# Head norms and V transposes between the input projection's units in block 2, units in another order, position rows copied later

## The diff under test

The 18 units come in the order 0 to 5, 14 to 17, 6 to 13, and the weight stream is packed to match. On TensorE the five head sums stand before units 3 to 7 in layer 0, and the five V transposes before units 8 to 12 in both layers, all in banks 6 and 7, one buffer. ScalarE and VectorE do their parts after the take or split of a unit. Where `m.loop` ran over units, the code is unrolled. The bias_rows transfer is issued after the units that block 2's layer 0 projection needs. Loads of ScalarE's Ln table are placed by hand in block 2.

```diff
+V_CHUNKS = [5] + list(range(14, IN2))
+IN_ORDER = list(range(6)) + list(range(14, IN2)) + list(range(6, 14))
...
-            before_scores = (MIX_IN + SPLIT_AHEAD + RAW_SLOTS) // RAW_SLOTS
+            before_scores = (DEPTH * UNITS_1 + IN2 + SPLIT_AHEAD + RAW_SLOTS) // RAW_SLOTS
             stream_in(1, before_scores)
             sp.dma_start(bias_rows, ...)
...
# TensorE
+            def v_to_tokens(n, c):
+                if n:
+                    m.add("vtr")
+                    pe.wait_ge(vt_ready, m.at("vtr"))
+                for b in range(6):
+                    last = nc.tensor.transpose(FLAT[:, 6 * T + b * P:6 * T + (b + 1) * P], U2[:, c, b * P:(b + 1) * P], IDENT[:])
+                last.then_inc(vt_done, 1)
+
+            def head_squares_summed(c):
+                m.add("hsq")
+                pe.wait_ge(hsq_ready, m.at("hsq"))
+                if c:
+                    pe.wait_ge(root_row, c)
+                for c0, c1 in ((0, T), (T, TA)):
+                    last = nc.tensor.matmul(FLAT[:, 6 * T + c0:6 * T + c1], HEAD_ONES, SQ[:, c % 2, c0:c1], start=True, stop=True)
+                last.then_inc(head_sum, 1)
...
-                chunk2(H2HI, H2LO, full, ready=True)
-                chunk2(H2HI, H2LO, full)
-                chunks2(2, H2HI, H2LO, full)
-                chunks2(2, H2HI, H2LO, True)
-                chunks2(4, H2HI, H2LO, full)
-                chunks2(8, H2HI, H2LO, True)
+                for t, c in enumerate(IN_ORDER):
+                    if l == 0 and 3 <= t < 8:
+                        head_squares_summed(t - 3)
+                    if 8 <= t < 13:
+                        if l == 0 and t == 8:
+                            pe.wait_ge(root_row, 5)
+                        v_to_tokens(t - 8, V_CHUNKS[t - 8])
+                    chunk2(H2HI, H2LO, full or c in (4, 5) or c >= 10, ready=t == 0)
                 sets_idle()
-                if l == 0:
-                    for c in range(5):
-                        m.add("hsq")
-                        pe.wait_ge(hsq_ready, m.at("hsq"))
-                        if c >= 2:
-                            pe.wait_ge(root_row, c - 1)
-                        for c0, c1 in ((0, T), (T, TA)):
-                            o = (4 + c % 2 * 2) * T
-                            last = nc.tensor.matmul(FLAT[:, o + c0:o + c1], HEAD_ONES, SQ[:, c % 2, c0:c1], start=True, stop=True)
-                        last.then_inc(head_sum, 1)
-                    v_to_tokens([5] + list(range(14, 18)))
...
# ScalarE
-                for c in range(2):
-                    take2(U2[:, c, :].unsqueeze(1), True)
-                with m.loop(act, (IN2 - 2) // 4, units=4, use0=2, use1=2, **QUAD) as i:
-                    for c in range(4):
-                        take2(U2[:, bass.ds(4 * i + c + 2, 1), :], True)
+                for t, c in enumerate(IN_ORDER):
+                    take2(U2[:, c, :].unsqueeze(1), True)
+                    if l == 0 and 3 <= t < 8:
+                        head_root(t - 3)
+                    if l == 0 and t < 5:
+                        head_squares(t)
+                    if 8 <= t < 13:
+                        v_to_tokens(V_CHUNKS[t - 8])
...
                 n2 = TA if full else T
+                act.preload_act_table(ACT.Ln)
                 squares(of_y2, n2)
                 root(n2)
+                act.preload_act_table(ACT.Ln)
                 squares_x(full, True)
...
+                act.preload_act_table(ACT.Ln)
                 squares_summed(of_y3, n2)
                 root(n2, summed=True)
+                if l == 0:
+                    act.preload_act_table(ACT.Ln)
...
# VectorE
-                for c in range(IN2):
+                for t, c in enumerate(IN_ORDER):
                     split_low()
+                    if l == 0 and 4 <= t < 9:
+                        h = t - 4
+                        dve.wait_ge(root_row, h + 1)
+                        STT(U2[:, h, :], U2[:, h, :], QKG[:, 3 + h:4 + h], TMP[:, h % 2, :], ALU.mult, ALU.mult).then_inc(head_normed, 1)
+                        dve.drain()
+                        turn(h)
```

More of the change, by code:

```diff
@@ L854, in _ @@
                 sum_squares(TA)
-                chunk2(H2HI, H2LO, full, ready=True)
-                chunk2(H2HI, H2LO, full)
-                chunks2(2, H2HI, H2LO, full)
-                chunks2(2, H2HI, H2LO, True)
-                chunks2(4, H2HI, H2LO, full)
-                chunks2(8, H2HI, H2LO, True)
+                for t, c in enumerate(IN_ORDER):
[6 more added lines that the diff above has]
+                    chunk2(H2HI, H2LO, full or c in (4, 5) or c >= 10, ready=t == 0)
                 sets_idle()
+                m.add("vtr")
+                pe.wait_ge(vt_ready, m.at("vtr"))
+                m.add("vs")
+                pe.wait_ge(v_staged, m.at("vs"))
                 if l == 0:
-                    for c in range(5):
-                        m.add("hsq")
-                        pe.wait_ge(hsq_ready, m.at("hsq"))
-                        if c >= 2:
-                            pe.wait_ge(root_row, c - 1)
-                        for c0, c1 in ((0, T), (T, TA)):
-                            o = (4 + c % 2 * 2) * T
-                            last = nc.tensor.matmul(FLAT[:, o + c0:o + c1], HEAD_ONES, SQ[:, c % 2, c0:c1], start=True, stop=True)
-                        last.then_inc(head_sum, 1)
-                    v_to_tokens([5] + list(range(14, 18)))
-                    m.add("vs")
-                    pe.wait_ge(v_staged, m.at("vs"))
                     with m.loop(pe, 4, qks=1, exp=12, sc=12, ptl=12, lo=6):
@@ L1375, in first_heads, with v_to_tokens, head_squares, head_root @@
                     heads(1, full, masked, bass.ds(j, 1), ((FIRST["qh"], U2[:, bass.ds(j + 1, 1), :]),), sink)
[L1377 to L1381, removed]
+            def v_to_tokens(c):
+                m.add("vt")
+                act.wait_ge(vt_done, m.at("vt"))
+                A(U2[:, c, :], FLAT[:, 6 * T:6 * T + TA], ACT.Copy).then_inc(vt_ready, 1)
+            def head_squares(c):
+                if c >= 2:
+                    act.wait_ge(head_sum, c - 1)
+                act.drain()
+                A(SQ[:, c % 2, :], U2[:, c, :], ACT.Square, scale=HD ** -0.5).then_inc(hsq_ready, 1)
+            def head_root(c):
+                act.wait_ge(head_sum, c + 1)
+                if c >= 2:
+                    act.wait_ge(head_normed, c - 1)
+                inverse_root(TMP[:, c % 2, :], FLAT[:, 6 * T:6 * T + TA]).then_inc(root_row, 1)
             for l in range(DEPTH):
@@ L1395, in _ @@
                     act.dma_start(CMASK[:], band[:, BW:BW + HD]).then_inc(in2, 16)
-                for c in range(2):
+                for t, c in enumerate(IN_ORDER):
                     take2(U2[:, c, :].unsqueeze(1), True)
-                with m.loop(act, (IN2 - 2) // 4, units=4, use0=2, use1=2, **QUAD) as i:
-                    for c in range(4):
-                        take2(U2[:, bass.ds(4 * i + c + 2, 1), :], True)
-                if l == 0:
[L1403 to L1415, removed]
+                    if l == 0 and 3 <= t < 8:
[4 more added lines that the diff above has]
+                        v_to_tokens(V_CHUNKS[t - 8])
+                if l == 0:
                     first_heads(True, False)
+                    m.add("roped")
+                    act.wait_ge(roped, m.at("roped", DEPTH * 2 * QKV))
                     high_parts(second_qk(0), qk_high)
@@ L2107, in _ @@
                 use = {0: m.n["use0"], 1: m.n["use1"]}
-                for c in range(IN2):
+                for t, c in enumerate(IN_ORDER):
                     split_low()
+                    if l == 0 and 4 <= t < 9:
[4 more added lines that the diff above has]
+                        turn(h)
                     if c in (range(5) if l else range(6, 14)):
-                        m.n[f"use{c % 2}"] = use[c % 2] + c // 2 + 1
-                        dve.wait_ge(taken[c % 2], m.at(f"use{c % 2}", 1))
+                        m.n[f"use{t % 2}"] = use[t % 2] + t // 2 + 1
+                        dve.wait_ge(taken[t % 2], m.at(f"use{t % 2}", 1))
                         turn(c)
+                    if t == (4 if l else 8):
+                        dve.drain().then_inc(roped, 1)
                 for p in range(2):
@@ L2118, in _ @@
                 if l == 0:
[L2120 to L2124, removed]
                     dve.drain().then_inc(roped, 1)
@@ L2133, in _ @@
                 else:
-                    dve.drain().then_inc(roped, 1)
                     first_qkv()
@@ L2253 @@
     for l in range(DEPTH):
-        units += list(chunks(a["w_in_2"][l][:, order])) + list(chunks(a["w_out_2"][l][rows]))
+        w_in = chunks(a["w_in_2"][l][:, order])
+        units += [w_in[c] for c in IN_ORDER] + list(chunks(a["w_out_2"][l][rows]))
         up, down = chunks(a["w_mlp_in_2"][l]), chunks(a["w_mlp_out_2"][l])
```

## The program it belongs to

```python
# layer 0 (even_mixer), for x (512 tokens) and ctx (256 tokens)
qa, ka, va, qb, kb, vb = split(h @ w_in)
qa, ka = rms_norm(qa, qk_g[0]), rms_norm(ka, qk_g[1])     # per head, 64 wide
qa, ka, qb, kb = apply_axial_rope(...)                    # x tokens only
o_a = gqa_attend(qa, ka, va)
o_b = diff_attend(qb, kb, vb, lam)
out = concat(o_a, o_b) @ w_out
# layer 1 (odd_mixer): no head norms, rope on qc and kc alone
o_c = windowed_attend(qc, kc, vc, ...)
o_d = neighborhood_attend(qd, kd, vd, ..., rpb)           # rpb: bias by relative position
```

## Where the time went without the edit

| what | value |
|---|---|
| median of 3 runs | 4348.33 us (4346.35 to 4352.66) |
| the profiled execution's own time | 4349.23 us |
| its span | 4347.4 us |
| TensorE matmul busy | 3881.6 us (89%) |
| VectorE / ScalarE busy | 2204.2 us (51%) / 1662.0 us (38%) |
| mean granted TensorE clock | 0.925 of full speed |
| unit of the input projection, one to the next | 8.4 us |
| last matmul of the projection ends, layer 0 / layer 1 | 2278.4 / 3526.1 us |
| one head sum at full clock (8 matmul records of two sums: 2.82 us) | 1.4 us |
| six transposes of one value chunk at full clock / at half | 0.85 / 1.54 us |
| one rotation of a chunk on VectorE | 2.9 us |
| bias_rows transfer, issued at 224.4 us | 4762.5 KB, 56.8 us to landing |

### Profiler output for the unedited kernel

One profiled execution on the slowest core, in us unless ns is written; L12 is line 12 of the kernel. 1 busy time (PEld: TensorE's weight loads), 2 busy tenths in 40 slices (PEclk: granted clock), 3 DMA queues, 4 the chain that ended last, 5 costly groups with the idle time before them and its releaser, 6 DMA issues.

```text
span 4347.4 us, 52378 instructions
## 1 busy us (share of the span) xinstructions
PE 3881.6 (89%) x18218; PEld 3150.1 (72%) x18218; DVE 2204.2 (51%) x3735; ACT 1662.0 (38%) x2456; POOL 53.2 (1%) x104
## 2 busy tenths in 40 slices
PE   7989978998999988999797767799998887788997
PEld 5878866876878866878585655688887676676885
DVE  4634457777643456777435554533323436645333
ACT  3333444323233344332426654422222336553222
POOL 0000000000000000001000000000000000000000
PEclk9999999999999999999897867999999987789998
DMA  3262313454221322446110000111111110112222
GB/s 117 90 99 83 107 63 112 143 168 146 92 76 56 107 97 73 143 135 215 51 63 5 0 0 7 37 63 63 62 63 53 63 34 0 26 41 65 95 92 72
DMA packets 117851, 334.42 MB, mean 77 GB/s; under 512 B 38127, under 2 KB 38895, under 8 KB 117103
## 3 DMA queue, kind: packets, MB, share of 16 engines
q1 hardware_dynamic: 83087, 269.06, 19.9%
q0 software_dynamic: 14400, 52.44, 3.8%
q10 hardware_dynamic: 20256, 11.53, 1.0%
HBM read 330.89 MB, written 6.97 MB: 78 GB/s over the span
## 4 chain that ended last, share of the span: by engine, by line
PE 75%; DVE 11%; ACT 6%; issue 3%; DVEq 2%; DMA 2%; ACTq 1%; SPq 0%
PE PS L374 12%; PE PS L376 11%; PE PS L375 11%; PE PS L724 10%; PE PS L727 10%; PE PS L725 10%; PE PS L761 2%; PE PS L781 2%; PE PS L755 2%; PE PS L424 1%; PE PS L512 1%; DMA RAW<-in_stream 1%; DVE PTL L1999 1%; DVE PB L1478 1%; PE PS L521 1%
## 5 line engine op out<-in xcount | busy, mean ns | idle before, releaser
L1488 DVE TENSOR_TENSOR WL<-RAW,WH 128x1024 fp32r<-128x1024 f32 x494 | 604.3, 1223 | 575.2 <-ACT WH L939 571.4
L939 ACT ACTIVATE WH<-RAW 128x1024 fp32r<-128x1024 f32 x494 | 521.3, 1055 | 705.9 <-PE PS L727 368.3
L374 PE MATMUL PS<-HHI,WH 128*128 128x512 f32 x1632 | 659.0, 404 | 53.7 <-DVE HLO L1525 36.7
L376 PE MATMUL PS<-HHI,WL 128*128 128x512 f32 x1632 | 646.0, 396 | 0.0
L375 PE MATMUL PS<-HLO,WH 128*128 128x512 f32 x1632 | 645.6, 396 | 0.0
L724 PE MATMUL PS<-H2HI,WH 128*128 128x512 f32 x1472 | 530.0, 360 | 46.0 <-DVE H2LO L1938 34.7
L725 PE MATMUL PS<-H2LO,WH 128*128 128x512 f32 x1472 | 499.9, 355 | 0.0
L727 PE MATMUL PS<-H2HI,WL 128*128 128x512 f32 x1472 | 436.2, 356 | 0.0
L374 PEld LDWEIGHTS PS<-HHI,WH 128*128 128x128 f32 x1632 | 310.3, 190 | 142.8 <-issue 46.8
L724 PEld LDWEIGHTS PS<-H2HI,WH 128*128 128x128 f32 x1472 | 280.3, 190 | 125.3 <-issue 40.5
L376 PEld LDWEIGHTS PS<-HHI,WL 128*128 128x128 f32 x1632 | 310.9, 191 | 72.0
(11 more groups left out here) (275 smaller groups left out, 6386.0 us busy)
## 6 DMA issues: line engine op xcount, KB each, us to landing
RAW<-in_stream SPq DMA_DIRECT2D x494, 512.0 KB, 3.3
MODW<-in_modw POOLq DMA_DIRECT2D x96, 512.0 KB, 4.2
bias_rows<-in_rpb SPq DMA_DIRECT2D x1, 4762.5 KB, 56.8
BIAS<-bias_rows ACTq DMA_DIRECT2D x20, 224.0 KB, 4.0
MEM<-in_mem ACTq DMA_DIRECT2D x3, 1024.0 KB, 4.7
X<-in_x SPq DMA_DIRECT2D x1, 2048.0 KB, 9.1
CROW<-in_crow POOLq DMA_DIRECT2D x4, 512.0 KB, 4.6
out<-X SPq DMA_DIRECT2D x1, 2048.0 KB, 7.4
```

Source lines behind the costliest of these rows:

```text
L374: nc.tensor.matmul(out, WH[:, slot, b * P:(b + 1) * P], hi, start=start, stop=False)
L376: return nc.tensor.matmul(out, WL[:, slot, b * P:(b + 1) * P], hi, start=False, stop=stop)
L939: A(WH[:, d, :], RAW[:, s, :], ACT.Copy).then_inc(high_split, 1)
L1488: TT(WL[:, d, :], RAW[:, s, :], WH[:, d, :].bitcast(F32), ALU.subtract).then_inc(split_ready, 1)
```

## Measured

New time over old: 1.0087, so slower.

| what | before | after |
|---|---|---|
| median | 4347.34 us (4344.16 to 4352.66, 4 runs) | 4385.10 us (4380.73 to 4392.53, 4 runs) |
| ratio of after to before | | 1.0087, 95% interval 1.0072 to 1.0102 |
| the profiled execution's own time | 4349.23 us | 4380.73 us |
| its span | 4347.4 us | 4378.9 us |
| mean granted TensorE clock | 0.925 | 0.921 |

The kernel became 0.87% slower. The medians differ by 37.8 us and the two profiled spans by 31.5 us: the profiled execution of the kernel after is the fastest of the four, and the one of the kernel before lies 1.9 us above its median.

The account below looks back on a forecast made before the run. TensorE was taken as the bound around the change, with projection units 8.4 us apart. Terms: -33.5 - 10.4 - 14.5 - 0.5 + 15.5 + 31.5 + 13 = +1.1 us, forecast as no change: 4349.5 us, range 4336 to 4365.

Parts of the forecast that it names:

- five transposes of 0.85 us in each layer: Between projection units, V transposes add only their own TensorE work; with five head sums of 1.4 us, 15.5 us in all.
- The clock behind the long stalls: After each of five idle stretches before units 4 to 8, half speed loses 2.6 us: 13 us added.
- The stall of the head sums: Before units 4 to 8, TensorE waits 6.3 us for ScalarE's previous root, five times: 31.5 us added.
- The sums and transposes themselves: Between units, five head sums of 1.4 us and five transposes of 0.85 us per layer add 15.5 us to TensorE.
- The gaps ahead of the attentions: Between last unit and first scores, gaps shrink to about 9 and 6.5 us: 33.5 and 10.4 us off, layers 0 and 1.
- The transfer of the position rows: Leaves block 1, where it starved TensorE for 12.0 us; with the clock's recovery, 14.5 us gained.
- The table preloads: Mostly hidden already, so placing them gains only 0.5 us.
- The strongest way to slower: Units between stalls stay at half speed, some 6 us more each: about 4379 us; chance of slower by over 0.2%: 0.29.

## Looking back

### Why the prediction was wrong

**The main cause.** The change took 31.5 us more by the spans of the two profiled executions. It gained 60.6 us: 16.9 in block 1, and 33.3 and 10.4 in the gaps ahead of the first attention in layers 0 and 1 of block 2. It added 91.6 us between the units of the two input projections. Of those, 52.0 us are waits of TensorE for ScalarE: five of about 6.3 us for a root (Ln and Exp of a head norm) and eight of 2.55 us for a copy of transposed V. Then 12.9 us are the head sums and transposes themselves, as a kernel without these waits shows, and 26.7 us are what is left; 25.8 of them fall in the thirteen steps with waits, where the clock was 0.79 to 0.85. With a second PSUM buffer for sums and transposes, so that TensorE waits for the step before the last one, the kernel took 4311.5 us instead of 4385.1 us, 0.9904 of the kernel before, with TensorE busy all through those stretches at a clock of 1.00. So the one buffer, handed back by ScalarE behind the take of the unit just finished, is what made the change slower.

**The step that failed: "five transposes of 0.85 us in each layer" as pure TensorE work.** The forecast followed the order of waits for the head sums and not for the V transposes, which use the same single buffer. The transposes of a value chunk wait for the copy of the chunk before. ScalarE makes that copy after the take (0.7 us) and the weight copy (about 1 us) of the unit just ended, so TensorE stood idle 2.55 us four times in each layer. These waits are 20.4 us, and the lower clock behind them cost 14.0 us more (7.2 in layer 0, 6.8 in layer 1): 34.4 us for which the forecast had nothing. The range left 15.5 us above its centre. With the transposes alone in two buffers, and the long waits for roots left in, the kernel took 4351.4 us, 0.9995 of the kernel before (interval 0.9984 to 1.0005). That is the no change that was forecast.

**The clock behind the long stalls: right.** The forecast put 13 us on it, 2.6 us after each of five stalls. In the five steps that have them the changed kernel lost 11.8 us beyond the waits against the kernel with two buffers. What had no term was the clock behind the eight short waits. Over the four steps of layer 1 with a 2.55 us wait each, 10.4 to 13.3 us long, the granted clock was 0.85, and in one such step of layer 0 0.87. With the waits removed it was 1.00. The Trainium skill ("TensorE: Matmul & The Clock Gate", section "What's actually happening") describes a gate with two states, 1.2 and 2.4 GHz, set by how busy the array has been; the trace agrees, with 0.50 right behind a stall and 1.00 later in the same unit.

**The stall of the head sums: right.** The forecast had 6.3 us, five times, 31.5 us. The waits were four of 6.34 us and one of 6.25 us. Two buffers for the sums alone brought the kernel down to 4345.8 us, 0.9977 of the kernel before.

**The sums and transposes themselves: a little too dear.** The forecast had 15.5 us from their lengths in the trace. In the kernel with two buffers they lengthened the two projections by 12.9 us.

**The gaps ahead of the attentions: right.** Forecast 33.5 and 10.4 us shorter, measured 33.3 and 10.4.

**The transfer of the position rows: right, slightly undersized.** Forecast 14.5 us (the 12.0 us wait and the clock behind it). Block 2 began 16.9 us earlier, and with the transfer alone moved the kernel before took 0.9963 of its time, 16 us less. In the changed kernel the attention under which the transfer now runs was 0.9 us shorter, and in the one profiled execution with the transfer alone moved it was 5.5 us longer, with TensorE's waits no longer and its clock 0.88 instead of 0.89. Whether the transfer gives a few us back there stays open.

**The table preloads: nothing that can be seen.** Forecast 0.5 us gained. The two stretches outside the projections and their gaps, which hold preloads (and the first of them the moved transfer), changed by -0.9 and +1.4 us, and no run took them apart.

**The strongest way to slower, half clock through whole units: it fell.** It named 4379 us, close to the measured time, but by another mechanism. Behind a stall the clock was 0.50, then 0.80, then 1.00 in three stretches of 4 us, and over the four steps with the long stalls it was 0.79, so it did come back within the units. The same time for another reason is no confirmation.

Added up, what differs from the forecast is 34.4 us for the short waits and the clock behind them, -2.6 for the sums and transposes, -2.4 for the transfer, -1.2 for the clock behind the long stalls, and 2.2 for the rest. That is 30.4 us, and with the forecast's own +1.1 us it is the 31.5 us of the spans. The small misses nearly cancel, so it is in part luck that the kernel without the short waits came so near to the forecast.

### What to carry to other kernels

When small work is slotted between units of a pipeline, write down for each wait of the busy engine what the other engine must do in order before it signals. If that list begins with "take the unit that has just finished", the wait is exposed every time, however idle the other engine is on average (ScalarE was busy for 25.95 us of the 74.3 us with the long stalls). A second buffer lets the busy engine wait for the step before the last, and here that removed all thirteen waits. Do this for every user of the buffer: here the long wait drew the eye, and the short one, eight times over, decided the forecast.

### What the runs showed of the hardware

Short holes in TensorE's work cost more than their length. The steps with waits of 52.0 us lost 25.8 us more at the lower clock, against the kernel in which a second buffer removed the waits. Waits of 2.55 us were enough: eight of them cost 20.4 us and 14.0 us of clock. Where the waits were removed the clock was 1.00 over 83.9 us with the same small matmuls in it. It was the idle time and not the small matmuls that brought the clock down.

Each root of the head norms shows two loads of ScalarE's function tables of 1.28 us each, one before Ln and one before Exp, 2.56 us of each 6.3 us stall. The Trainium skill ("ScalarE: Activation LUTs", section "What ACT_TABLE_LOAD costs") gives about 1283 ns for a load, and the trace agrees. The Trainium skill (the same page, section "Table sets: the hidden batching unit") names a set that holds both functions, so that Ln and then Exp would need one load; in this trace both loads stand in each of the five head roots, and no run here tried the other set.
